# A later start for the seven-slot weight ring, and the softmax division on VectorE instead of GpSimd

## Chip, cores and metric

One Trainium2 chip, eight cores, no traffic between them: each core computes 256 of the 2048 tokens from the whole weights. The metric is the device time of the slowest core in microseconds.

## What is computed

One layer of a streaming encoder in float32, cut here to what matters:

```
h    = concat(meta_tokens, x)                       # 16 meta tokens ahead of 2048
proj = rms_norm(h) @ w_in                           # q | k | v | g_attn | u_pool | g_pool
a    = sliding-window attention with sinks (rope(q), rope(k), v)
         # per chunk of 64: softmax over [16 meta keys | 128 band keys | sink], 16 heads, 2 key heads
p    = trailing means of u_pool over 2, 4, 8, 16 tokens, minus u_pool, @ pool_w, * pool_scale
mix  = concat(a * silu(g_attn), p * silu(g_pool))
out  = rms_norm(h + mix @ w_out)[:, 16:]
```

## The kernel before

**Units.** The weights come as 102 units of 128 x 1024 floats (512 KB each), in one fixed order: units 0 to 19 are q, k and v, 20 to 35 the attention gates, 36 to 52 the pool inputs u (with pool weights 0 at unit 49), 53 to 69 the pool gates (with pool weights 1 at unit 59), 70 to 101 the output projection, eight units for each of its four column groups. Every product is made of float32r parts: for each unit ScalarE copies the raw block to a high half `wh` (line 545), VectorE subtracts to get the low half `wl` (line 828), and TensorE multiplies with both. From unit 74 on, four further slots `xw_h`, `xw_l` make the ring of halves eight deep.

**Order.** Each engine runs one program written out by hand, a loop over the units n; small steps are hung in at fixed n. SyncE issues all weight loads (`load`, line 401) and waits in front of load n until the unit that had the same raw slot has been split (`w_low`). The raw ring has three slots (`raw`). From unit LATE on it has seven: slots 3 to 6 lie in the tile `mixed`, which until then holds the gated attention and pool outputs. So the first load into slot 3 also waits until both attention halves (`att_lo`) and all eight pool blocks (`mix_lo`, line 1018) have been split out of `mixed` (lines 405 to 408). LATE (line 134) is unit 75, hence that first load is unit 78, the first unit of the second column group.

**Attention.** Four windows of 64 queries, c = 0 to 3. Window c has its scores made after unit SCORES_AT[c] (30, 36, 44, 53; line 184). VectorE takes maxima (`maxima`, one unit later), ScalarE the exponentials (`exponentials`, line 662), VectorE the sums and their reciprocal (`sums`, line 981, two units later). GpSimd then multiplies the probabilities with the reciprocal (`divide`, line 508) in three instructions: the 16 meta columns of eight blocks into `p_meta`, and the 128 band columns of four blocks, twice, in place. TensorE transposes the result five and eight units after the scores (`probs`), ScalarE and VectorE split it (`p_h`, `p_l`, `pr`), ScalarE spreads the meta part into `pm` (`meta_blocks`), and `attend` (three matmuls, the last with `pm`, line 1378) follows eight and eleven units after the scores.

**Pooling.** For each tile j of u, VectorE evacuates `u_buf` (line 934), GpSimd makes the window sums (line 504), VectorE the difference `dif` (line 950), ScalarE its high half `dif_h` and VectorE its low half `dif_l` (line 955). The pool products of unit 49 and of unit 59 wait for four `dif_l` each.

The order of two steps on ScalarE is needed below: at unit 40 it first copies `dif_h` of tile 0 and then makes `pm` for window 0, second key head.

```
LATE = AT_OUT - AT_OUT % RAW_RING + 2 * RAW_RING          # line 134: 75
...
if n == LATE + RAW_RING:                                  # line 405: unit 78
    sp.wait_ge(att_lo, TILES)
    sp.wait_ge(mix_lo, U_TILES)
```

Of the kernel before, what the change touches and what calls it, by code (L numbers as in the profile page):

```python
# [19 lines left out]
ALU = mybir.AluOpType  # L20
# [17 lines left out]
KVH = 2  # L38
PAIRS = HEADS // 2
PPK = PAIRS // KVH  # L40
BAND = 2 * CHUNK
KEYS = BAND + META
WINDOWS = TOK // CHUNK
# [54 lines left out]
AT_Q1, AT_OUT = AT["q", 1, PAIRED], AT["out", 0, 0]  # L98
# [12 lines left out]
RAW_RING, W_RING = 3, 4  # L111
# [19 lines left out]
    return n - LAST_SLOTS + 1  # L131


LATE = AT_OUT - AT_OUT % RAW_RING + 2 * RAW_RING


def raw_slot(n):
    if n < EARLY:
        return n % EARLY_RING
    return n % RAW_RING if n < LATE else (n - LATE) % EARLY_RING  # L140

# [9 lines left out]
def raw_freed_by(n):  # L151

    return max(m for m in range(n) if RAW_SLOTS[m] == RAW_SLOTS[n]) + 1
# [30 lines left out]
SCORES_AT = (30, 36, 44, 53)  # L184
# [20 lines left out]
def build(nc, x_t, x_halo_t, x_own, weights, gain, sinks, pool_scale, fgain, rope_c, ident_c, mask_c, out):  # L205
    ctx = ExitStack()
    with ctx:
        def sb(name, shape, dt=F32, where=ctx):
            return where.enter_context(nc.sbuf_tensor(name, shape, dt))

        def sem(name):
            return ctx.enter_context(nc.semaphore(name))
# [71 lines left out]
        p_meta = sb("p_meta", [P, 2, PAIRS, META])  # L284
# [18 lines left out]
        stat = sb("stat", [P, 2, 7, PAIRS])  # L303
# [28 lines left out]
        s_done, s_chain, max_ready, exp_done, r_ready, p_norm = (  # L332
            sem("s_done"), sem("s_chain"), sem("max_ready"), sem("exp_done"), sem("r_ready"), sem("p_norm"))
# [14 lines left out]
        def prob(c):  # L348
            return (prob_a, prob_b)[c % 2]

        def fin_at(t, i):
            return fin[:, t, i:i + 1]
# [8 lines left out]
        def first_unit(k, g):  # L361
            return 2 * (k // 2) + g
# [11 lines left out]
        def history(j):  # L374
            return 2 << (j // 2)

        def pool_tile_sums(j):

            return sum(i // 2 + 1 for i in range(j + 1))
# [20 lines left out]
        def _(sp):  # L400
            def load(n):
                if n >= EARLY_RING:

                    sp.wait_ge(w_low, raw_freed_by(n))
                if n == LATE + RAW_RING:

# [9 lines left out]
            for n in range(FIRST, AT_Q1):  # L416
                kind, _, i = SEQUENCE[n]
                if kind == "kv":
                    sp.dma_start(halo_t[:, ts(i, HALO_STEP), :], x_halo_t[i]).then_inc(halo_in[i], 16)
                else:  # L420
                    sp.dma_start(xt[:, 2 * i:2 * i + 2, :], x_t[i]).then_inc(x_in[i], 16)
                load(n)
# [32 lines left out]
        @block.gpsimd  # L455
        def _(pool):
            nc.gpsimd.memset(half_c[:], -0.5).then_inc(zeroed, 1)
            nc.gpsimd.memset(s_a[:], 0.0).then_inc(zeroed, 1)
            nc.gpsimd.memset(ones[:], 1.0).then_inc(zeroed, 1)

            nc.gpsimd.memset(vm_hl[:, :, 1, :].bitcast(F32), 0.0).then_inc(zeroed, 1)

            for i in range(1, HALO_STEPS):
                if i > 1:
                    pool.wait_ge(x_sums, i - 1)
                pool.wait_ge(halo_sq, i + 1)
                first = halo_t[:, 0:HALO_STEP, :] if i == 1 else halo_sum[:]
                nc.gpsimd.tensor_tensor(halo_sum[:], first, halo_t[:, ts(i, HALO_STEP), :], ALU.add).then_inc(x_sums, 1)
            pool.wait_ge(zeroed, 1)
            pool.wait_ge(x_ms, 2)  # L470
            nc.gpsimd.tensor_tensor(nrm[:, 1, :], nrm[:, 0, :], half_c[:], ALU.pow).then_inc(rstd_ready, 1)
            pool.wait_ge(rstd_ready, 1)
            nc.gpsimd.tensor_copy(wide[:], nrm[:, 1, :].unsqueeze(2).broadcast_to([P, 1 + TILES, P])
                                  ).then_inc(rstd_wide, 1)
            pool.wait_ge(const_in, 16 * N_CONST)

            def by_token(m):
                return nrm[:, 1, :].unsqueeze(2).unsqueeze(3).broadcast_to([P, 1 + TILES, m, HALF])

            def turned(i, m):  # L480
                return rope[:, :, ts(i, HALF)].unsqueeze(2).broadcast_to([P, 1 + TILES, m, HALF])

            def blocks(a):
                return rope_k[:, a, :, :].rearrange("p t (v s d) -> p s t v d", v=KVH, s=2)
            nc.gpsimd.tensor_tensor(rope_k[:, 0, :, :].rearrange("p t (g d) -> p t g d", d=HALF), turned(0, 2 * KVH),
                                    by_token(2 * KVH), ALU.mult).then_inc(k_scaled, 1)
            for s in range(2):

                nc.gpsimd.tensor_tensor(blocks(1)[:, s], turned(1 + s, KVH), by_token(KVH), ALU.mult
                                        ).then_inc(k_scaled, 1)  # L490

            def window_sums(j):

                pool.wait_ge(f_evac, FEATURE_NO["u", j] + 1)
                if j > 0:

                    pool.wait_ge(dif_ready, j)
                src, lo = u_buf[:, j % 2, :], HIST - history(j)
                for k in range(j // 2 + 1):
                    d = 1 << k  # L500
                    if k > 0:
                        pool.wait_ge(u_sum, (pool_tile_sums(j - 1) if j else 0) + k)
                    dst = (s_a, s_b)[k % 2]
                    nc.gpsimd.tensor_tensor(dst[:, lo + d:UCOLS], src[:, lo:UCOLS - d], src[:, lo + d:UCOLS],
                                            ALU.add).then_inc(u_sum, 1)
                    src, lo = dst, lo + d

            def divide(c):

                pool.wait_ge(r_ready, c + 1)  # L510
                def scaled(dst, js, ks):
                    src = prob(c)[:, js, ks]
                    nc.gpsimd.tensor_tensor(dst, src, stat[:, c % 2, 5, js].unsqueeze(2).broadcast_to(list(src.shape)),
                                            ALU.mult).then_inc(p_norm, 1)
                scaled(p_meta[:, c % 2, :, :], slice(0, PAIRS), slice(BAND, KEYS))
                for v in range(KVH):
                    js = slice(PPK * v, PPK * (v + 1))
                    scaled(prob(c)[:, js, 0:BAND], js, slice(0, BAND))

            for n in range(UNITS):  # L520
                for c in range(WINDOWS):
                    if n == SCORES_AT[c] + 2:
                        divide(c)
                for j in range(U_TILES):
                    if n == U_END[j] + 1:
                        window_sums(j)


            pool.wait_ge(fg_in, 16)
            for c in range(OUTS - 1):  # L530
                for t in range(TILES):
                    pool.wait_ge(h_sq, TILES * c + t + 1)
                    nc.gpsimd.tensor_tensor(h[:, t, ts(c, BANK)], h[:, t, ts(c, BANK)], fg[:, ts(c, BANK)], ALU.mult  # L533
                                            ).then_inc(h_gain, 1)
            for t in range(TILES):

                pool.wait_ge(f_ms, t + 1)
                nc.gpsimd.tensor_tensor(fin_at(t, F_RSTD), fin_at(t, F_MS), half_c[:, 0:1],
                                        ALU.pow).then_inc(f_r, 1)
# [277 lines left out]
        def _(dve):  # L817
            tt, tsc, stt = nc.vector.tensor_tensor, nc.vector.tensor_scalar, nc.vector.scalar_tensor_tensor
# [94 lines left out]
            def keys_low():  # L913
                dve.wait_ge(k_hi, 1)
                for (dst, src), (high, _) in zip(key_parts(kwin_l), key_parts(kwin_h)):
                    last = tt(dst, src, high.bitcast(F32), ALU.subtract)
                last.then_inc(k_lo, 1)
# [63 lines left out]
            def sums(c):  # L981
                st = stat[:, c % 2]
                dve.wait_ge(exp_done, c + 1)
                tt(st[:, 2, :], st[:, 2, :], st[:, 4, :], ALU.add).then_inc(s_chain, 1)
                dve.wait_ge(s_chain, 3 * (c + 1) + 1)
                nc.vector.reciprocal(st[:, 5, :], st[:, 2, :]).then_inc(r_ready, 1)

            def own_block():

                dve.wait_ge(const_in, 16 * N_CONST)  # L990
                for r in range(2):
                    rows = ts(r, DH)
                    nc.vector.tensor_reduce(blk[rows, :], ident[rows, rows].rearrange("p (j m) -> p j m", j=PPK), AX_X,
                                            ALU.add).then_inc(blk_ready, 1)
# [57 lines left out]
            for k in range(FIRST):  # L1052
                input_low(k)
                for g in range(2):
                    n, cols = first_unit(k, g), ts(k % 2, BANK)
# [61 lines left out]
            for i, (t, cols) in enumerate(LAST_PIECES):  # L1117
                c = OUTS - 1
# [10 lines left out]
                n = c + sum(s == t for s, _ in LAST_PIECES[:i])  # L1129
# [405 lines left out]
```

## Time and profile before

| | us |
|---|---|
| median of 2 runs | 333.88 (332.52 to 335.24) |
| profiled execution, its own time | 334.01 |
| its span (slowest core, core 2) | 332.1 |
| spans of the eight cores | 327.4 to 332.1 |
| TensorE busy | 317.9 (96%) |
| VectorE busy | 228.7 (69%) |
| ScalarE busy | 194.5 (59%) |
| GpSimd busy | 48.1 (14%) |

The span runs from a core's first instruction to its last; the execution's own time is 1.9 us longer. A matmul's end is modelled: 512 columns are shown as 0.39 us, though the next one starts 0.227 us later. An idle time in square brackets stands ahead of the instruction that ends it, with what released it.

### The profile page before, as it was taken

How to read it: one execution, taken by the hardware profiler on the slowest of the kernel's cores; microseconds unless marked ns; L12 is line 12 of the kernel's file. 1: busy time of each engine (PE TensorE's matmuls, PEld its weight loads, DVE VectorE, ACT ScalarE, POOL GpSimd, SP SyncE). 2: the span in 40 equal slices, each digit the busy share in tenths (PEclk: the TensorE clock that was granted, in tenths of full speed). 3: DMA queues.
4: the chain of work that ended last, by engine and by line, in shares of the span. 5: the costliest groups of instructions: out<-in, count | busy, mean ns of one | idle time of the engine just before them, and what ended most of it. 6: DMA issues, size and time to landing. Idle time of an engine off the chain costs nothing. (4 is left out here: it accounts for less than half of the span.)

```text
span 332.1 us, 4964 instructions; the slowest of 8 cores (327.4 to 332.1 us)
## 1 busy us (share of the span) xinstructions
PE 317.9 (96%) x1854; PEld 280.5 (84%) x1854; DVE 228.7 (69%) x349; ACT 194.5 (59%) x367; POOL 48.1 (14%) x56
## 2 busy tenths in 40 slices
PE   6999999999999999999999999999996999999990
PEld 4888888888889899999999888888885888888890
DVE  1777957569999897677768759898841778744112
ACT  4778765974564768557646777964522666534122
POOL 0000222400000211411646220000000030301200
PEclk9999999999999999999999999999999899999997
DMA  7999899372858674545364335757628999900043
GB/s 198 268 333 327 268 332 335 121 228 94 228 180 237 192 239 135 182 133 159 126 170 178 102 103 182 197 204 266 200 81 232 304 336 296 322 29 0 0 128 126
DMA packets 20344, 64.52 MB, mean 194 GB/s; under 512 B 2784, under 2 KB 3552, under 8 KB 19936
## 3 DMA queue, kind: packets, MB, share of 16 engines
q1 hardware_dynamic: 20176, 64.19, 61.5%
q8 instruction: 15, 0.25, 0.3%
q14 instruction: 9, 0.07, 0.1%
q10 hardware_dynamic: 144, 0.01, 0.0%
HBM read 62.10 MB, written 2.10 MB: 193 GB/s over the span
## 5 line engine op out<-in xcount | busy, mean ns | idle before, releaser
L828 DVE TENSOR_TENSOR wl<-raw,wh 128x1024 fp32r<-128x1024 f32 x62 | 78.7, 1270 | 28.3 <-ACT wh L545 28.2
L1252 PE MATMUL ps<-act,wh 128*128 128x512 f32 x256 | 90.8, 398 | 0.2 <-DVE wl L828 0.2
L545 ACT ACTIVATE wh<-raw 128x1024 fp32r<-128x1024 f32 (+1 forms) x68 | 69.0, 1021 | 27.2 <-DMA raw<-in_weights 16.2
L1253 PE MATMUL ps<-act,wl 128*128 128x256 f32 x256 | 72.1, 282 | 0.0
L1252 PEld LDWEIGHTS ps<-act,wh 128*128 128x128 f32 x256 | 48.2, 188 | 11.0 <-DVE wl L828 0.4
L1253 PEld LDWEIGHTS ps<-act,wl 128*128 128x128 f32 x256 | 48.4, 189 | 0.1
L1151 PE MATMUL ps<-act,wl 128*128 128x258 f32 (+3 forms) x128 | 36.9, 288 | 0.0
L1153 PE MATMUL ps<-act,wh 128*128 128x258 f32 (+3 forms) x128 | 36.5, 285 | 0.0
L1152 PE MATMUL ps<-act,wh 128*128 128x258 f32 (+3 forms) x128 | 36.4, 284 | 0.0
L1151 PE MATMUL ps<-wh,mix_l 128*128 128x512 f32 (+1 forms) x72 | 27.2, 378 | 2.7 <-DVE wl L828 2.7
L1152 PE MATMUL ps<-wh,mix_h 128*128 128x512 f32 (+1 forms) x72 | 27.0, 375 | 0.0
L1153 PE MATMUL ps<-wl,mix_h 128*128 128x512 f32 (+1 forms) x72 | 26.8, 372 | 0.0
L1152 PE MATMUL ps<-xw_h,mix_h 128*128 128x512 f32 (+1 forms) x72 | 26.3, 366 | 0.0
L1151 PE MATMUL ps<-xw_h,mix_l 128*128 128x512 f32 (+1 forms) x72 | 26.3, 366 | 0.0
L1153 PE MATMUL ps<-xw_l,mix_h 128*128 128x512 f32 (+1 forms) x72 | 26.3, 366 | 0.0
L1152 PEld LDWEIGHTS ps<-act,wh 128*128 128x128 f32 x128 | 24.2, 189 | 0.0
L1151 PEld LDWEIGHTS ps<-act,wl 128*128 128x128 f32 x128 | 24.1, 188 | 0.0
L1153 PEld LDWEIGHTS ps<-act,wh 128*128 128x128 f32 x128 | 24.1, 188 | 0.0
L533 POOL TENSOR_TENSOR h<-h,fg 128x512 f32<-128x512 f32 x6 | 7.6, 1291 | 104.6 <-ACT h_squares L724 104.6
L828 DVE TENSOR_TENSOR wl<-mixed,wh 128x1024 fp32r<-128x1024 f32 x9 | 12.6, 1425 | 11.9 <-ACT wh L545 11.9
L1151 PEld LDWEIGHTS ps<-wh,mix_l 128*128 128x128 f32 x72 | 13.9, 193 | 5.5 <-DVE wl L828 3.1
L545 ACT ACTIVATE wh<-h 128x1024 fp32r<-128x1024 f32 (+1 forms) x13 | 12.9, 993 | 8.7 <-DMA h<-in_weights 4.5
(184 smaller groups left out, 635.3 us busy)
## 6 DMA issues: line engine op xcount, KB each, us to landing
raw<-in_weights SPq DMA_DIRECT2D x72, 512.0 KB, 4.5
mixed<-in_weights SPq DMA_DIRECT2D x15, 512.0 KB, 8.1
h<-in_weights SPq DMA_DIRECT2D x11, 512.0 KB, 14.5
xt<-in_x_own SPq DMA_DIRECT2D x2, 1024.0 KB, 16.3
h<-in_x_own SPq DMA_DIRECT2D x4, 512.0 KB, 7.0
out<-h SPq DMA_DIRECT2D x8, 256.0 KB, 3.1
raw<-in_weights SPq DMA_DIRECT2D x6, 256.0 KB, 6.0
xt<-in_x_t SPq DMA_DIRECT2D x6, 256.0 KB, 13.4
```

What stands on the lines that cost most here:

```text
L533: nc.gpsimd.tensor_tensor(h[:, t, ts(c, BANK)], h[:, t, ts(c, BANK)], fg[:, ts(c, BANK)], ALU.mult).then_inc(h_gain, 1)
L545: return nc.scalar.activation(dst, src, ACT.Copy, scale=scale)
L828: tt(split_slot(n, wl, xw_l), raw_buf(n), split_slot(n, wh, xw_h).bitcast(F32), ALU.subtract).then_inc(w_low, 1)
L1151: mm(out_ap, x_l, y_h, start=first, stop=False)
L1152: mm(out_ap, x_h, y_h, start=False, stop=False)
L1153: return mm(out_ap, x_h, y_l, start=False, stop=last)
L1252: mm(ps[:, bank, :], w_h, act[:, k, :, NEAR:COLS], start=k == 0, stop=False)
L1253: return mm(ps[:, bank, 0:TOK], w_l, act_h[:, k, NEAR:COLS], start=False, stop=k == KT - 1)
```

## The change

LATE becomes unit 78, so units 75 to 80 use the three slots of `raw`, and the first load into `mixed` is that of unit 81. The three multiplications of each window leave GpSimd and follow the reciprocal in VectorE's `sums`; a wait of VectorE for its own reciprocal comes with them.

```diff
-LATE = AT_OUT - AT_OUT % RAW_RING + 2 * RAW_RING
+LATE = AT_OUT - AT_OUT % RAW_RING + 3 * RAW_RING
...
-            def divide(c):
-
-                pool.wait_ge(r_ready, c + 1)
-                def scaled(dst, js, ks):
-                    src = prob(c)[:, js, ks]
-                    nc.gpsimd.tensor_tensor(dst, src, stat[:, c % 2, 5, js].unsqueeze(2).broadcast_to(list(src.shape)),
-                                            ALU.mult).then_inc(p_norm, 1)
...
             for n in range(UNITS):
-                for c in range(WINDOWS):
-                    if n == SCORES_AT[c] + 2:
-                        divide(c)
...
                 nc.vector.reciprocal(st[:, 5, :], st[:, 2, :]).then_inc(r_ready, 1)
+                dve.wait_ge(r_ready, c + 1)
+
+                def scaled(dst, js, ks):
+                    src = prob(c)[:, js, ks]
+                    tt(dst, src, st[:, 5, js].unsqueeze(2).broadcast_to(list(src.shape)), ALU.mult).then_inc(p_norm, 1)
+                scaled(p_meta[:, c % 2, :, :], slice(0, PAIRS), slice(BAND, KEYS))
+                for v in range(KVH):
+                    js = slice(PPK * v, PPK * (v + 1))
+                    scaled(prob(c)[:, js, 0:BAND], js, slice(0, BAND))
```

In the rows of order below, line numbers are those of the kernel that the row is from; the changed one is shorter, so its line 813 is line 828 of before, 976 is the new multiplication, 1024 is 1030, 1028 is 1034, 919 is 934 and 935 is 950.

SyncE's queue before, from the load of the last norm's gain `fg` on, which stands behind the load of unit 70:

```order
L446 DMA fg<-in_fgain 128x2048 [waits s_done]
L409 DMA raw<-in_weights 128x1024 [waits w_low] x7
L409 DMA mixed<-in_weights 128x1024 [waits mix_lo,att_lo,w_low]
L409 DMA mixed<-in_weights 128x1024 [waits w_low] x3
L409 DMA raw<-in_weights 128x1024 [waits w_low] x3
```

And the same place now:

```order
L446 DMA fg<-in_fgain 128x2048 [waits s_done]
L409 DMA raw<-in_weights 128x1024 [waits w_low] x10
L409 DMA mixed<-in_weights 128x1024 [waits mix_lo,att_lo,w_low]
L409 DMA mixed<-in_weights 128x1024 [waits w_low] x3
L409 DMA raw<-in_weights 128x1024 [waits w_low] x3
```

Three loads (units 78, 79, 80) moved ahead of the wait for `mix_lo` and `att_lo`; the order of the units is the same.

VectorE before, around the reciprocal of window 1 (loop position 38), from the sums of the probabilities to the first `dif` of the pooling:

```order
L984 TENSOR_TENSOR stat<-stat 128x8 [waits exp_done]
L986 RECIPROCAL stat<-stat 128x8 [waits s_chain]
L828 TENSOR_TENSOR wl<-raw,wh 128x1024 [waits w_high]
L1002 TENSOR_TENSOR pr<-ps,pr 64x128 [waits pm_ready,pr_hi]
L1004 TENSOR_TENSOR p_l<-ps,p_h 128x512 [waits pt_hi]
L1030 TENSOR_TENSOR att<-ps,pv_low 64x256 [waits pv_low_moved]
L1030 TENSOR_TENSOR att<-ps,pv_low 64x256
L1034 SCALAR_TENSOR_TENSOR mixed<-att,mixed 128x4x64 [waits g_silu,pv_added]
L934 TENSOR_TENSOR u_buf<-ps,rstd_row 128x258 [waits unit_done]
L828 TENSOR_TENSOR wl<-raw,wh 128x1024 [waits w_high]
L950 SCALAR_TENSOR_TENSOR dif<-s_a,u_buf 128x256 [waits u_sum]
```

And now:

```order
L971 RECIPROCAL stat<-stat 128x8 [waits s_chain]
L976 TENSOR_TENSOR p_meta<-prob_b,stat 128x128 [waits r_ready]
L976 TENSOR_TENSOR prob_b<-prob_b,stat 128x4x128 x2
L813 TENSOR_TENSOR wl<-raw,wh 128x1024 [waits w_high]
L996 TENSOR_TENSOR pr<-ps,pr 64x128 [waits pm_ready,pr_hi]
L998 TENSOR_TENSOR p_l<-ps,p_h 128x512 [waits pt_hi]
L1024 TENSOR_TENSOR att<-ps,pv_low 64x256 [waits pv_low_moved]
L1024 TENSOR_TENSOR att<-ps,pv_low 64x256
L1028 SCALAR_TENSOR_TENSOR mixed<-att,mixed 128x4x64 [waits g_silu,pv_added]
L919 TENSOR_TENSOR u_buf<-ps,rstd_row 128x258 [waits unit_done]
L813 TENSOR_TENSOR wl<-raw,wh 128x1024 [waits w_high]
L935 SCALAR_TENSOR_TENSOR dif<-s_a,u_buf 128x256 [waits u_sum]
```

Three instructions stand between the reciprocal and everything that followed it, down to `dif`; nothing else on VectorE changes places. GpSimd loses its twelve multiplications and nothing else.

## Rows read from the trace of the kernel before

**Rows 1.** The page, its second part: TensorE's granted clock in 40 slices of 8.3 us.
```profile
PEclk9999999999999999999999999999999899999997
```
**Rows 2.** Spans and mean granted clock of three cores.
```profile
core 2: 332.1 us, clock 0.989
...
core 4: 330.5 us, clock 0.993
...
core 6: 330.6 us, clock 0.995
```
**Rows 3.** SyncE's waits on core 2: line, releaser, us in total, times, longest.
```profile
SPq L408 <- DVE mix_l L1018: 9.4, 1, 9.4
```
**Rows 4.** Timeline of core 2, units 75 to 78: start us, us, engine, line, operation, idle before.
```profile
240.32 1.23 DVE L828 TENSOR_TENSOR xw_l<-raw,xw_h 128x1024 fp32r<-128x1024 f32 x1 [0.47 <-ACT xw_h L545]
...
248.53 0.42 DVE L1018 TENSOR_TENSOR mix_l<-mixed,mix_h 128x256 fp32r<-128x256 f32 x1
...
249.05 2.10 SPq L409 DMA_DIRECT2D mixed<-in_weights  x4
...
254.25 1.06 ACT L545 ACTIVATE wh<-mixed 128x1024 fp32r<-128x1024 f32 x1 [6.90 <-DMA mixed<-in_weights]
...
253.53 0.39 PE L1153 MATMUL ps<-xw_l,mix_h 128*128 128x512 f32 x1
256.62 0.74 PE L1151 MATMUL ps<-wh,mix_l 128*128 128x512 f32 x1 [2.70 <-DVE wl L828]
...
260.14 0.39 PE L1153 MATMUL ps<-wl,mix_h 128*128 128x512 f32 x1
```
**Rows 5.** Timelines of cores 4 and 6, TensorE, first matmul of unit 78.
```profile
256.56 0.50 PE L1151 MATMUL ps<-wh,mix_l 128*128 128x512 f32 x1 [0.94 <-DVE wl L828]
...
256.58 0.50 PE L1151 MATMUL ps<-wh,mix_l 128*128 128x512 f32 x1 [1.08 <-DVE wl L828]
```
**Rows 6.** GpSimd's line 513 (ns min/median/max) and VectorE's groups by form, one row.
```profile
L513 POOL TENSOR_TENSOR prob_b<-prob_b,stat x4: 1038/1040/1040, 133.2 to 195.1; 128x512 f32<-128x512 f32 x4
...
L513 POOL TENSOR_TENSOR p_meta<-prob_b,stat x2: 402/838/1275, 131.9 to 193.8; 128x128 f32<-128x128 f32 x2
...
L1057 DVE TENSOR_TENSOR wl<-raw,wh 128x512 fp32r<-128x512 f32 x6 | 4.1, 689 | 3.8 <-ACT wh L545 3.8
```
**Rows 7.** Timeline of core 2, VectorE, window 1, and one undisturbed L1034 later.
```profile
131.63 0.20 DVE L986 RECIPROCAL stat<-stat 128x8 f32<-128x8 f32 x1
...
134.77 0.70 DVE L1034 SCALAR_TENSOR_TENSOR mixed<-att,mixed 128x256 f32<-128x256 f32 x1
...
135.73 1.30 DVE L828 TENSOR_TENSOR wl<-raw,wh 128x1024 fp32r<-128x1024 f32 x1
136.95 0.41 DVE L950 SCALAR_TENSOR_TENSOR dif<-s_a,u_buf 128x256 f32<-128x256 f32 x1
...
146.72 0.43 DVE L1034 SCALAR_TENSOR_TENSOR mixed<-att,mixed 128x256 f32<-128x256 f32 x1
```
**Rows 8.** Timeline of core 2, ScalarE and TensorE, from `dif_h` to `attend`.
```profile
137.40 0.42 ACT L545 ACTIVATE dif_h<-dif 128x256 fp32r<-128x256 f32 x1 [2.31 <-DVE dif L950]
137.72 1.27 ACT L545 ACTIVATE pm<-pr,blk 128x128 fp32r<-128x128 f32 x4
...
139.94 0.39 PE L1378 MATMUL ps<-pm,vm_hl 128*128 128x512 f32 x1
```
**Rows 9.** Timeline of core 6, the same `pm` and `attend`.
```profile
140.09 1.27 ACT L545 ACTIVATE pm<-pr,blk 128x128 fp32r<-128x128 f32 x4
...
141.41 0.50 PE L1378 MATMUL ps<-pm,vm_hl 128*128 128x512 f32 x1
```
**Rows 10.** Timeline of core 2, VectorE, behind the reciprocals of windows 0, 2 and 3.
```profile
116.78 2.06 DVE L828 TENSOR_TENSOR wl<-raw,wh 128x1024 fp32r<-128x1024 f32 x1
...
162.79 1.27 DVE L828 TENSOR_TENSOR wl<-raw,wh 128x1024 fp32r<-128x1024 f32 x1 [2.29 <-ACT wh L545]
...
196.56 1.23 DVE L828 TENSOR_TENSOR wl<-raw,wh 128x1024 fp32r<-128x1024 f32 x1 [2.85 <-ACT wh L545]
```

More of the change, by code:

```diff
@@ L506, in window_sums @@
                     src, lo = dst, lo + d
-            def divide(c):
-                pool.wait_ge(r_ready, c + 1)
-                def scaled(dst, js, ks):
-                    src = prob(c)[:, js, ks]
-                    nc.gpsimd.tensor_tensor(dst, src, stat[:, c % 2, 5, js].unsqueeze(2).broadcast_to(list(src.shape)),
-                                            ALU.mult).then_inc(p_norm, 1)
[L515 to L518, printed above, removed]
             for n in range(UNITS):
-                for c in range(WINDOWS):
-                    if n == SCORES_AT[c] + 2:
-                        divide(c)
                 for j in range(U_TILES):
```

## The prediction

> **What bounds the kernel now.** I read the page's shares and clock first, then the cores, then the queue's waits, then the timelines of the two places that the change touches. TensorE is busy for 96% of the span, so only gaps in its own stream can cost or give time. The reader should see in the clock row that it stays at the full level (2.4 GHz) up to one slice, the 32nd, from 257 to 266 us, which has an 8 where all others but the last have a 9 [rows 1]. The cores are not equal: core 2 is the slowest at 332.1 us and has the lowest clock, cores 4 and 6 follow at 330.5 and 330.6 [rows 2]. The metric is the slowest core, so a gain on core 2 counts only down to the next one.
>
> The gap behind that 8 is on core 2 at unit 78. Its weights are the first that go into `mixed`, and SyncE waits 9.4 us in front of them for the last `mix_l` [rows 3]. That `mix_l` starts at 248.53; the load goes out at 249.05 and lands at 254.25, where ScalarE's copy begins; VectorE makes the low half, and TensorE, which had started its last matmul of unit 77 at 253.53, goes on at 256.62 after 2.70 us of idle time [rows 4]. Cores 4 and 6 stop at the same place for 0.94 and 1.08 us [rows 5].
>
> **The change: the ring.** It takes three loads past that wait. No load now waits for more than before: 78, 79 and 80 wait for the splits of 75, 76 and 77, and 81 inherits the wait for `mix_l`, which it stood behind anyway. The second of the four `xw_l` of units 74 to 77, unit 75's, runs from 240.32 to 241.55 [rows 4], so load 78 leaves at 241.6, not 249.05. From issue to the first matmul it took 256.62 - 249.05 = 7.6 us; that gives 249.2, and TensorE wants the unit at 253.8. It is 4.6 us early, and the landing would have to be that much slower to be felt. Load 80 leaves behind unit 77's split, which ends as `mix_l` starts, at 248.6, and is usable at 256.2; a unit is 12 matmuls of 0.227 us, 2.72 us, so it is wanted at 253.8 + 5.4 = 259.2. Load 81 leaves when the old 78 did and is wanted three units later, at 261.9. So this gap should go on every core, and nothing that I see is late next in this stage.
>
> What the gap costs, on core 2: from 253.53 to 260.14 TensorE starts nine matmuls. Nine steps of 0.227 are 2.0 us, it took 6.6, so 4.6 us are lost [rows 4]: about 2.9 as the gap itself, 1.7 because the eight matmuls after it ran at the low level (1.2 GHz), 0.44 us apart. On cores 4 and 6 the mean clock shows no such loss [rows 2]; there I count the idle time plus 0.3 us, because the idle time is counted from the modelled end of the matmul before and the first one afterwards is itself longer (0.50): 1.2 and 1.4 us. Without the gap the three spans are 332.1 - 4.6 = 327.5, 330.5 - 1.2 = 329.3 and 330.6 - 1.4 = 329.2. The metric falls by 2.8 us, not by 4.6.
>
> **The change: the division.** It takes 0.40 + 2 x 1.04 = 2.5 us per window from GpSimd, which is idle enough that this gives nothing by itself [rows 6]. It adds three instructions to VectorE. The trace has no VectorE instruction with a reciprocal spread along its columns. The nearest row, two float32 operands of 128 x 512 from SBUF, is 0.69 us [rows 6]; the 128-column one must lie between a quarter of that, 0.17, and GpSimd's 0.40, and I take 0.25. That is 0.25 + 2 x 0.69 = 1.63, less 0.08 for each of the two overlaps (VectorE's next instruction starts 0.08 us before the end of the last: 135.73 + 1.30 against 136.95 [rows 7]), 1.5 us with the wait for the reciprocal. As bounds I keep 1.4 and GpSimd's own 2.5. A loss of nothing is possible only where VectorE waits anyway.
>
> Four windows, place by place:
>
> - Windows 2 and 3 (reciprocals shortly ahead of 162.79 and 196.56): VectorE then sits idle for 2.29 and 2.85 us until ScalarE has the next `wh` [rows 10]. 1.5 us fit in. Cost 0. Were that cover gone, 1.5 us would fall on `wl`, and the rings would carry it.
> - Window 0: VectorE is full. But while GpSimd multiplies, VectorE's `wl` takes 2.06 us at 116.78 [rows 10] against 1.23 in the undisturbed row at 196.56, so 0.8 of the 1.5 comes back at once. What remains delays the split of unit 36 and with it load 39. I cost it at 0 to 0.2 us, as the next `wl` waits for ScalarE, and keep 1.5 as the upper end (the whole of it passed on through load 39).
> - Window 1 is where it counts. Behind the reciprocal at 131.63, in VectorE's order, stand `wl`, `pr`, `p_l`, two `att`, the gating, `u_buf`, another `wl` and `dif` at 136.95 [rows 7]; all move by 1.5 us. Some comes back, because GpSimd no longer runs beside them: the gating at 134.77 took 0.70 against 0.43 at 146.72, and `wl` 1.30 against 1.23 [rows 7], together with smaller bits 0.4. So `dif` moves by 1.1. ScalarE stands waiting for it: 2.31 us idle, then `dif_h` at 137.40, and right behind it the four copies of `pm`, until 137.72 + 1.27 = 138.99 [rows 8]. TensorE needs `pm` for the third matmul of `attend`, at 139.94 on core 2. `pm` would be ready at 140.1 and the matmul can start 0.05 later (as on core 6, where `pm` ends at 141.36 and the matmul starts at 141.41 [rows 9]): core 2 loses 0.2 to 0.3 us. Core 6 already waits there: it loses the full 1.1.
>
> GpSimd's window sums move too: those of tile 4 stood behind the division of window 2 and can now run beside VectorE's three products. The rows show what such a meeting costs: the same `p_meta` product took 0.40 us undisturbed and 1.27 beside `wl` [rows 6]. The Trainium skill (page "SBUF — State Buffer", section "Who interferes with whom") says that a VectorE instruction with two SBUF inputs contends with a GpSimd instruction that reads SBUF, and that the loser stands still for the whole instruction. It thus speaks against the move at window 2, where by it VectorE's products could end 0.9 us later, past the 0.8 us of idle time that is left there, and the sum would be up to 0.1 us more; I estimate this from the durations above and leave it out. By the rows, the 2.29 us cover it and the sum has 0.
>
> **The sum.** Core 2: 327.5 + 0.3 = 327.8. Core 4, whose slack at `attend` I take to be like core 2's: 329.3 + 0.3 = 329.6. Core 6: 329.2 + 1.1 = 330.3. The slowest is core 6, and 330.3 + 1.9 (time around the span: 334.01 - 332.1) is 332.2 us. The profiled execution stands 0.1 us above the median of the two runs (333.88), so the forecast is 1.7 us, 0.5%, under it.
>
> **Rivals.**
>
> 1. *The full gain.* VectorE's products cost TensorE nothing, because the reciprocal comes a little earlier or core 6's late `pm` was chance. Then cores 4 and 6 end at 329.3: 331.2 us. For it: core 2 has about 0.9 us between `pm` and its matmul. Against it: 1.1 is more than 0.9, and on core 6 there is none.
> 2. *No gain.* Load 78 goes out early but its data come late, or another core's start decides: 334.0 us. For it: TensorE's gap ended with a transfer, and eight cores read at once. Against it: 4.6 us of spare time.
> 3. *Slower.* The delay at window 0 is passed on through load 39 to the maxima of window 1, so that `dif` on a core like 6 comes 1.5 + 1.1 = 2.6 us later. The gap in front of the third matmul of `attend` then is over 2.7 us, which on core 2 at unit 78 was the gap after which TensorE's clock fell to the low level; by that same price, 1.7 us, it falls here too. 329.2 + 2.6 + 1.7 + 1.9 = 335.4 us. It decides from a gap of about 2.7 us; cores 4 and 6 had 0.9 and 1.1 without a drop. For it: ScalarE already stands waiting for `dif`. Against it: each step has to pass its delay on in full.
> 4. *The change doesn't do what it says:* the order rows rule that out for both parts.
>
> **How the numbers follow.** Forecast (332.2, give or take 0.6) 0.5; full gain (331.2, down to 330 if the cores start more evenly) 0.22; no gain (333 to 334.3) 0.17; slower (335.4 and more) 0.11. A range from 330.2 to 334.3 holds the first three nearly whole and leaves out the last, some 0.14 in all. The high end of the products (2.5 us each instead of 1.5) adds 1.0 to core 6 and gives 333.2, inside it. A measurement of this kernel can tell about 2% from no change, 6.7 us: faster than 327.2 needs a core that starts earlier than any here, 0.03; slower than 340.6 needs several clock drops, 0.03; within, 0.94.
>
> **What would show it.** Right: no wait of TensorE for `wl` at unit 78 on any core, the first `mixed` load being unit 81's, no 8 in the 32nd slice of the clock; three products on VectorE of 0.2 to 0.4 and twice 0.6 to 0.7 us behind each reciprocal; idle time of VectorE behind windows 2 and 3 shorter by 1.5 us; `dif` of tile 0 some 1.1 us later against `attend`, and on some core a wait for `pm` at line 1378 of up to 1.5 us. Wrong: a wait at units 79 to 82, products over 1 us, a wait of TensorE between 118 and 132 us (window 0), or at unit 49 or 59 for `dif_l`; or a slowest core that is late from the start of the kernel, which I have not costed.

## The result, and the profile after

The changed kernel takes 332.81 us (median of 35 runs), the kernel before beside it 334.45 us (34 runs): a ratio of 0.9939, 95% interval 0.9926 to 0.9953. The forecast of 332.2 us and its range hold. The profiled execution took 331.83 us with a span of 329.6 us, 2.2 us around it. In some runs of a kernel some cores, on one die or on both, show a lower clock than the rest (cores 2 to 5 in the first run of `division_alone`), and every time below is the median of the runs within 1.5% of that kernel's fastest.

The page of the changed kernel, three of its lines (busy time of the engines, then TensorE's granted clock in 40 slices):

```profile
span 329.6 us, 4964 instructions; the slowest of 8 cores (328.3 to 329.6 us)
PE 316.3 (96%) x1854; PEld 279.2 (85%) x1854; DVE 233.6 (71%) x361; ACT 194.0 (59%) x367; POOL 35.3 (11%) x44
PEclk9999999999999999999999999999999999999997
```

The page is that of core 1, the slowest. The 8 of the 32nd slice [rows 1] is gone, on the other cores too (none shows a fall of the granted clock before its last unit ends), and the eight cores, whose spans lay 4.7 us apart (327.4 to 332.1), now lie within 1.3 us. VectorE has 12 instructions more, GpSimd 12 less.

**The ring.** Timeline of core 2 around unit 78, from SyncE's queue (SPq), VectorE and TensorE; it answers to [rows 4]:

```profile
240.64 6.65 SPq L409 DMA_DIRECT2D raw<-in_weights  x3
...
247.42 1.78 SPq L409 DMA_DIRECT2D mixed<-in_weights  x4
```

```profile
246.85 0.42 DVE L1012 TENSOR_TENSOR mix_l<-mixed,mix_h 128x256 fp32r<-128x256 f32 x1
247.19 1.22 DVE L813 TENSOR_TENSOR wl<-raw,wh 128x1024 fp32r<-128x1024 f32 x1
```

```profile
252.78 0.39 PE L1147 MATMUL ps<-xw_l,mix_h 128*128 128x512 f32 x1
253.01 0.39 PE L1145 MATMUL ps<-wh,mix_l 128*128 128x512 f32 x1
```

The loads of units 78 to 80 go into `raw` from 240.64 on; the first into `mixed` is unit 81's, at 247.42, behind `mix_l`. The low half of unit 78 is ready at 247.19 + 1.22 = 248.41. TensorE takes it at 253.01, 0.23 us behind the last matmul of unit 77: 4.6 us to spare, and no idle time.

**The division in window 1.** Core 2 again, VectorE, ScalarE, TensorE; the rows answer to [rows 7, 8]. The last row is core 1's, the slowest:

```profile
130.89 0.20 DVE L971 RECIPROCAL stat<-stat 128x8 f32<-128x8 f32 x1
131.13 0.29 DVE L976 TENSOR_TENSOR p_meta<-prob_b,stat 128x128 f32<-128x128 f32 x1
131.34 1.28 DVE L976 TENSOR_TENSOR prob_b<-prob_b,stat 128x512 f32<-128x512 f32 x2
...
137.41 0.42 DVE L935 SCALAR_TENSOR_TENSOR dif<-s_a,u_buf 128x256 f32<-128x256 f32 x1
```

```profile
137.87 0.42 ACT L530 ACTIVATE dif_h<-dif 128x256 fp32r<-128x256 f32 x1 [3.54 <-DVE dif L935]
138.19 1.26 ACT L530 ACTIVATE pm<-pr,blk 128x128 fp32r<-128x128 f32 x4
```

```profile
139.50 0.50 PE L1372 MATMUL ps<-pm,vm_hl 128*128 128x512 f32 x1 [0.17 <-ACT pm L530]
...
141.22 0.50 PE L1372 MATMUL ps<-pm,vm_hl 128*128 128x512 f32 x1 [1.01 <-ACT pm L530]
```

From the reciprocal to `dif` it is 137.41 - 130.89 = 6.5 us, where it was 136.95 - 131.63 = 5.3. ScalarE stands 3.54 us in front of `dif_h` instead of 2.31, `pm` follows, and every core waits for it: 0.17 to 1.01 us.

**What a unit takes.** TensorE counts up when it has finished a unit. From one count to the next, over the eight cores of a profiled execution:

| kernel | unit 42 (with the second attend of window 0) | unit 60 | unit 78 | landing of the last four stores |
|---|---|---|---|---|
| before | 4.11 on six, 4.44, 4.63 | 3.22 to 3.26 | 2.72 to 7.31 | 3.1 to 3.2 |
| changed | 4.54 to 5.39 | 2.80 | 2.72 | 3.8 to 4.5 |

Two columns were in no step of the prediction as something that moves: unit 60, 0.42 to 0.46 us shorter on every core, and the landing (the median time of a core's four last stores from issue to arrival), 0.7 to 1.3 us longer on every core.

**Unit 60** begins at window 2. GpSimd on core 1, before and then changed:

```profile
160.99 2.04 POOL L513 TENSOR_TENSOR prob_a<-prob_a,stat 128x512 f32<-128x512 f32 x2
162.98 1.61 POOL L504 TENSOR_TENSOR s_a<-u_buf 128x263 f32<-128x263 f32 x1
```

```profile
161.75 0.63 POOL L504 TENSOR_TENSOR s_a<-u_buf 128x263 f32<-128x263 f32 x1 [7.69 <-DVE dif L935]
162.45 1.15 POOL L504 TENSOR_TENSOR s_b<-s_a 128x261 f32<-128x261 f32 x1
```

Before, the window sums of tile 4 stood behind the division; now they start as soon as `dif` of tile 3 is there. That brings `dif` of tile 5, for which ScalarE stands waiting, and all that ScalarE does behind it, about 0.9 us earlier against TensorE, up to `wl` of unit 60. Of this wait, before (core 1), nothing is left:

```profile
PE ps L1252 <- DVE wl L828: 0.2, 1, 0.2
```

**The last stores.** Each core writes its last 1 MB in four stores at the very end. Core 6, before and then changed: the four stores leaving, the bandwidth of microseconds that follow (last number, GB/s), the median from issue to landing.

```profile
325.34 1.80 SPq L451 DMA_DIRECT2D out<-h  x4
...
326.00:327.00 1.00, 0.00 (x0) 0.00 (x0) 0.00 (x0) 0.15 (x1) 0.00 (x0) 1.00 0.83 309
327.00:328.00 1.00, 0.00 (x0) 0.00 (x0) 0.00 (x0) 0.00 (x0) 0.00 (x0) 0.83 1.10 326
328.00:329.00 1.00, 0.00 (x0) 0.00 (x0) 0.00 (x0) 0.00 (x0) 0.00 (x0) 0.50 1.00 324
...
out<-h SPq DMA_DIRECT2D x4, 256.0 KB, 3.2
```

```profile
323.02 1.80 SPq L451 DMA_DIRECT2D out<-h  x4
...
324.00:325.00 1.00, 0.00 (x0) 0.00 (x0) 0.00 (x0) 0.00 (x0) 0.00 (x0) 0.81 1.08 356
325.00:326.00 1.00, 0.00 (x0) 0.00 (x0) 0.00 (x0) 0.00 (x0) 0.00 (x0) 0.50 1.09 219
326.00:327.00 1.00, 0.00 (x0) 0.00 (x0) 0.00 (x0) 0.00 (x0) 0.00 (x0) 0.50 1.02 281
327.00:328.00 1.00, 0.00 (x0) 0.00 (x0) 0.00 (x0) 0.00 (x0) 0.00 (x0) 0.50 0.76 141
...
out<-h SPq DMA_DIRECT2D x4, 256.0 KB, 3.9
```

Before, core 7 issued the same stores at 322.82, 2.5 us from core 6; now at 322.87, 0.15 from it. In the kernel before, the gap at unit 78 was longer on one core of each pair (0 and 1, 2 and 3, 4 and 5, 6 and 7), by 2.5, 4.6, 0.8 and 1.4 us; together with what the cores had lost before it, that kept the two of a pair 2.5 to 3.4 us apart.

### The profile page after: what moved, and what is told of

The parts are those of the page before. It is cut to its first block, busy times and chain, and to the rows that moved or that the text cites. A ratio compares the mean times of both kernels' runs of the same rounds, so it can differ in the third digit from the quotient of the medians.

```text
span 329.6 us, 4964 instructions; the slowest of 8 cores (328.3 to 329.6 us)
## 1 busy us (share of the span) xinstructions
PE 316.3 (96%) x1854; PEld 279.2 (85%) x1854; DVE 233.6 (71%) x361; ACT 194.0 (59%) x367; POOL 35.3 (11%) x44
## 4 chain that ended last, share of the span: by engine, by line
PE 85%; issue 4%; DMA 3%; ACT 3%; SPq 2%; DVE 1%; ACTq 0%; POOLq 0%; POOL 0%; DVEq 0%
PE ps L1246 18%; PE ps L1145 14%; PE ps L1147 14%; PE ps L1146 14%; PE ps L1247 9%; DMA h<-in_weights 3%; PE ps L1208 2%; PE ps L1209 1%; SPq L415 1%; PE ps L1172 1%; PE ps L1176 1%; PE ps L1171 1%; PE ps L1345 1%; PE ps L1356 1%; PE ps L1344 1%
## 5 line engine op out<-in xcount | busy, mean ns | idle before, releaser
L813 DVE TENSOR_TENSOR wl<-raw,wh 128x1024 fp32r<-128x1024 f32 x65 | 83.2, 1283 | 28.3 <-ACT wh L530 28.2
L530 ACT ACTIVATE wh<-raw 128x1024 fp32r<-128x1024 f32 (+1 forms) x71 | 71.9, 1024 | 29.9 <-DMA raw<-in_weights 24.3
L1146 PE MATMUL ps<-wh,mix_h 128*128 128x512 f32 (+1 forms) x72 | 26.3, 365 | 0.0
L1145 PE MATMUL ps<-wh,mix_l 128*128 128x512 f32 (+1 forms) x72 | 26.3, 365 | 0.0
L813 DVE TENSOR_TENSOR xw_l<-raw,xw_h 128x1024 fp32r<-128x1024 f32 x10 | 12.2, 1224 | 11.6 <-ACT xw_h L530 11.6
L530 ACT ACTIVATE xw_h<-raw 128x1024 fp32r<-128x1024 f32 x10 | 10.6, 1062 | 12.9 <-PE ps L1147 7.5
L813 DVE TENSOR_TENSOR wl<-h,wh 128x1024 fp32r<-128x1024 f32 x11 | 13.4, 1223 | 5.1 <-ACT wh L530 5.0
```

The source lines that it names most:

```text
L530: return nc.scalar.activation(dst, src, ACT.Copy, scale=scale)
L813: tt(split_slot(n, wl, xw_l), raw_buf(n), split_slot(n, wh, xw_h).bitcast(F32), ALU.subtract).then_inc(w_low, 1)
L1145: mm(out_ap, x_l, y_h, start=first, stop=False)
L1146: mm(out_ap, x_h, y_h, start=False, stop=False)
```

## The experiments

My theory after the result: the ring gives the whole gain; the products of window 1 take part of it back through `dif`, `dif_h` and `pm`; taking the division of window 2 off GpSimd gives 0.43 us at unit 60; and the stores of a pair that ends together take another part back.

**One part alone.** `ring_alone` is the kernel before with one line changed:

```
-LATE = AT_OUT - AT_OUT % RAW_RING + 2 * RAW_RING
+LATE = AT_OUT - AT_OUT % RAW_RING + 3 * RAW_RING
```

> The kernel before with the ring's part of the change alone: seven raw slots from unit 78 on, the division stays on GpSimd. My theory (the ring gives the whole gain, VectorE's products take 0.4 to 1.3 us of it back at unit 42, GpSimd's relief gives 0.42 us at unit 60): no wait of TensorE for wl at unit 78, no wait for pm at unit 42 on six of the cores (0.3 to 0.5 us on the other two, as before), but TensorE's wait for wl at unit 60 (0.2 to 0.5 us) is there again. The sum for the slowest core is the profiled 331.8 us of the changed kernel, less 0.8 to 1.3, plus 0.4: 331.0 to 331.5, a ratio to the kernel before of about 0.992. Rival 1 (the products cost the metric nothing, since the slowest core is slow from its start): the same ratio as the whole change, 0.994, with no change at unit 42. Rival 2 (the division's move is itself worth something, and part of the gain is its): a smaller gain than the whole change, 0.996 or more, and on some core a wait left at unit 78.

Measured: 331.75 us, ratio 0.9934 (0.9909 to 0.996). Unit 78 takes 2.72 us on all cores, unit 42 4.11 on seven and 5.16 on one, unit 60 3.23 to 3.28 again. The core with 5.16, core 4, shows both waits in its list of waits (us in total, times, longest):

```profile
PE ps L1378 <- ACT pm L545: 0.8, 1, 0.8
...
PE ps L1252 <- DVE wl L828: 0.2, 1, 0.2
```

The time is 0.25 us above the range that was expected. By its ratio the ring alone has the gain of the whole change, 0.9934 against 0.9939, which the intervals do not tell apart; the units do. Unit 42 did change and no wait is left at unit 78, so rivals 1 and 2 fall in the units. In the ratio rival 2 is not excluded by this run alone, since its 0.996 is the end of the interval; the next one bears on it.

`division_alone` is the changed kernel with that line as before.

> The changed kernel with the ring's part undone: three raw slots until unit 81, VectorE multiplies. My theory: TensorE waits for wl at unit 78 again, 0.9 to 2.9 us on the cores whose mix_l ends late, with a fall of the granted clock where the gap is over about 2.7 us; at unit 42 the wait for pm stands as in the changed kernel (0.2 to 1.0 us), at unit 60 no wait. On the slowest core of before (332.1 us span) that is +0.3 to +1.0 at unit 42 and -0.4 at unit 60: a ratio of 1.000 to 1.002. Rival 1 (products cost nothing): 0.999, by the 0.4 us at unit 60. Rival 2 (the move of the division is worth part of the gain): 0.997 or less.

Of this execution only cores 0, 1, 6 and 7 are read: unit 42 took 4.57 to 4.63, unit 60 2.80, unit 78 up to 4.37. It was run again for a time:

> The changed kernel with the ring's part undone, once more, for a time beside the kernel before. By the units of its first profile: TensorE waits at unit 78 again on one core of most pairs (up to 4.6 us lost on a core whose gap is over 2.7 us), unit 42 takes 4.5 to 5.4 us instead of 4.11 (plus 0.4 to 1.3), unit 60 2.80 instead of 3.24 (minus 0.4), and because the gap drives the cores of a pair 2 us and more apart, their last stores land in 3.1 to 3.2 us each. Theory: the division's move alone changes the slowest core by 0 to +0.9 us, a ratio of 1.000 to 1.003. Rival (the move has a part in the gain): 0.997 or less.

Measured: 334.57 us, ratio 1.0011 (0.9977 to 1.0045): the division's move by itself gives nothing that the interval, 0.8 us down to 1.5 us up, would show. Unit 42 takes 4.55 to 5.21, unit 60 2.80, unit 78 up to 5.66. The pairs are 1.3 to 3.4 us apart; the expected landing of 3.1 to 3.2 was met within 0.1 us by the two over 2 us (3.1 to 3.3) and not by the two at 1.3 and 1.5 us (3.3 to 3.8).

**Where the gain at unit 60 comes from.** `ring_sums_first` adds to `ring_alone` that GpSimd does its division of window 2 behind, not ahead of, the window sums due at the same unit:

```
 for c in range(WINDOWS):
-    if n == SCORES_AT[c] + 2:
+    if n == SCORES_AT[c] + 2 and c != 2:
         divide(c)
 for j in range(U_TILES):
     if n == U_END[j] + 1:
         window_sums(j)
+if n == SCORES_AT[2] + 2:
+    divide(2)
```

> The ring's part alone, and on GpSimd the window sums of tile 4 stand ahead of the division of window 2 (at the same place of the loop they stood behind it). VectorE gets nothing more to do. My theory (the 0.42 us at unit 60 came back because the sums of tile 4 no longer stood behind the division): the sums of tile 4 start right behind dif of tile 3, at about 160 instead of 163 us, dif of tile 5 comes about 1.2 us earlier, and TensorE's wait at unit 60 goes (a unit of 2.80 instead of 3.22 us) with the division still on GpSimd; the ratio is about 0.0012 below that of the ring alone, near 0.991. Rival (it came back because GpSimd's products no longer disturb VectorE's and ScalarE's work at window 2): the wait at unit 60 stays at 0.2 to 0.5 us and the ratio is that of the ring alone.

Measured: 332.23 us, ratio 0.9955 (0.9923 to 0.9987). Unit 60 takes 2.80 on all cores, with the division still on GpSimd: it was the order on GpSimd, and the rival falls. Unit 49, the pool product, grew at the same time from 2.87 to 3.81 us. GpSimd, VectorE and TensorE on core 1:

```profile
161.28 0.61 POOL L504 TENSOR_TENSOR s_a<-s_b 128x257 f32<-128x257 f32 x1
...
162.22 3.02 POOL L513 TENSOR_TENSOR prob_a<-prob_a,stat 128x512 f32<-128x512 f32 x2
```

```profile
162.34 2.00 DVE L830 TENSOR_TENSOR wl<-raw,wh 128x1024 fp32r<-128x1024 f32 x1 [2.29 <-ACT wh L547]
164.26 1.26 DVE L957 TENSOR_TENSOR dif_l<-dif,dif_h 128x256 fp32r<-128x256 f32 x1
```

```profile
165.62 0.36 PE L1153 MATMUL ps<-dif_h,wl 128*128 128x256 f32 x1 [0.70 <-issue]
```

The division now runs beside `wl`, which takes 2.00 us where 1.22 is undisturbed, and beside `dif_l`, 1.26 instead of 0.42; unit 49 starts its products 0.1 us after that `dif_l` ends. The units add up to -0.43 + 0.94 = +0.5 us, and the medians, 332.23 and 331.75, are 0.5 apart, but the intervals of the two ratios overlap widely, so the price rests on the units. I had not expected it; the expected ratio, near 0.991, was missed.

**Why `pm` is late.** `pm_first` is the changed kernel with one step of ScalarE moved:

```
+if n == PROBS_AT[0, 1] + 2:
+    meta_blocks(0, 1)
 for j in range(U_TILES):
     if n == POOLED_HIGH_AT[j]:
         pooled_high(j)
 for (c, v), at in PROBS_AT.items():
-    if n == at + 2:
+    if n == at + 2 and (c, v) != (0, 1):
         meta_blocks(c, v)
```

> The changed kernel, with ScalarE's order changed at one place: the four copies of pm for the second attend of window 0 stand ahead of dif_h of tile 0, not behind it. My theory (pm is late at unit 42 only because ScalarE stands at dif_h, which waits for VectorE's dif behind the products of window 1): the wait for pm goes on every core, the unit takes 4.1 us instead of 4.5 to 5.4, and the time falls by the 0.8 to 1.3 us that the slowest cores lose there: about 331.0, a ratio of 0.991. Rival 1 (pm waits for VectorE's own pr, which the products delay as well): the wait stays, at least by half, and the time is that of the changed kernel, 0.994. Rival 2 (the wait goes but the time does not, since a later wait or a core's late start takes its place): the unit is 4.1 us on all cores, the ratio 0.993 to 0.994.

Measured: 331.54 us, ratio 0.9942 (0.991 to 0.9973). Unit 42 takes 4.11 us on all eight cores, unit 60 2.80. Rival 1 falls. In the ratio rival 2 could stand, so it was run beside the changed kernel:

> ScalarE makes the four copies of pm ahead of dif_h at that one place, as before, now beside the changed kernel itself. Theory: unit 42 is 4.11 us and unit 60 2.80 on all cores, 0.4 to 1.3 us of TensorE's time less per core than in the changed kernel; of that the metric sees what the start of the cores and the meeting of the last stores (0 to 1.9 us) leave: a median 0.3 to 1.0 us below that of the changed kernel. Rival (the end is set by the meeting, which a gain on all cores does not change): the same median within 0.3 us, though unit 42 is short.

Measured: 331.71 us, ratio 0.9926 (0.9891 to 0.9962), against 332.55 us and 0.9944 for the changed kernel on the same chip. The medians are 0.8 us apart, as expected; the intervals of the ratios overlap, so this rests on the medians and on the units (4.11 and 2.80 on all cores once more).

`one_product_more` goes the other way, with one more VectorE instruction ahead of the products of window 1 (shortened):

```
+if c == 1:
+    twice = prob(c)[:, 0:PPK, 0:BAND]
+    tt(twice, twice, twice, ALU.max).then_inc(s_extra, 1)
+    dve.wait_ge(s_extra, 1)
 dve.wait_ge(r_ready, c + 1)
```

> The changed kernel with one more VectorE instruction of 128 x 512 (a maximum of a tile with itself, which leaves the values as they are) ahead of the products of window 1. It takes 0.69 us less the overlap, 0.6. Theory (dif of tile 0 stands behind the products in VectorE's order, and pm behind dif_h in ScalarE's): dif and pm come 0.6 us later and TensorE's wait for pm grows by 0.6: unit 42 of 5.1 to 6.0 us on all cores, where it was 4.5 to 5.4. Rival (VectorE has room there and the wait for pm has another cause, such as ScalarE's own copies): unit 42 stays at 4.5 to 5.4.

Measured, one run: 334.30 us. Unit 42 takes 5.12 to 5.75 us on six cores, and 7.77 and 7.87 on cores 0 and 2: these two missed the expectation, on the long side. The shortest wait for `pm` rose from 0.17 to 0.74 us, 0.57 for an instruction of 0.64 less the overlap. Core 2 (the wait; then three stretches with length, TensorE busy, granted clock, DMA share, GB/s):

```profile
143.27 0.50 PE L1377 MATMUL ps<-pm,vm_hl 128*128 128x512 f32 x1 [1.95 <-ACT pm L531]
```

```profile
135.00:141.00 6.00, 6.00 (x52) 1.00 0.52 174
144.70:147.00 2.30, 2.30 (x12) 0.50 0.29 55
148.00:155.00 7.00, 7.00 (x57) 1.00 0.49 156
```

Behind the wait of 1.95 us the granted clock is 0.50, the low level of 1.2 GHz, for over 2 us. Core 6, with a wait of 1.36, kept its full clock.

**Window by window.** `late_windows` has the ring, with the division on GpSimd in windows 0 and 1 and on VectorE in windows 2 and 3 (shortened; VectorE's products count on a semaphore of their own, on which TensorE waits for them):

```
+ON_POOL = (0, 1)
...
+for c in ON_POOL:
+    if n == SCORES_AT[c] + 2:
+        divide(c)
...
+if c in ON_POOL:
+    return
 dve.wait_ge(r_ready, c + 1)
```

> The ring's part whole, and the division moved to VectorE in windows 2 and 3 alone; GpSimd keeps it in windows 0 and 1. Theory (the loss at unit 42 is that of window 1, the gain at unit 60 that of window 2): unit 42 takes 4.11 us on most cores, with a wait for pm of up to 0.8 us on one or two as in the kernel before, and unit 60 takes 2.80 on all. Rival (the loss at unit 42 comes from the move as a whole, such as another state of the rings): unit 42 of 4.5 us and more on all cores. In the time the meeting of the last stores (up to 1.9 us) covers part of it: a ratio of 0.990 to 0.994.

Measured: 331.21 us, ratio 0.99 (0.9863 to 0.9936). Unit 42 takes 4.11 us on seven cores and 4.71 on one, unit 60 2.80 on all. So the loss comes with windows 0 and 1, the gain with windows 2 and 3; that it is window 1's and window 2's, `one_product_more` and `ring_sums_first` show. This kernel has the lowest median of all, 1.3 us under the changed kernel's and 0.5 under `ring_alone`'s, but it ran on another chip and the intervals of the ratios overlap, so that it is the fastest is not shown.

**The last stores.** The changed kernel was run once more with a forecast for its pairs:

> The changed kernel as it is, once more, beside the next one on the same chip. From the six profiles so far I read: two cores that belong together (0 and 1, 2 and 3, 4 and 5, 6 and 7) whose last matmuls end within about 1.2 us of each other write their last outputs more slowly (median landing of the four last stores 3.4 to 4.5 us), and where they end 1.8 us or more apart the landing is 3.1 to 3.2. Theory (the last stores of a pair meet): every pair of this run obeys that, whatever the gap comes to here; unit 42 is 4.5 to 5.4 us long and unit 60 2.80 on all cores. Rival 1 (the longer landing belongs to the changed kernel, not to the meeting): about 4 us on every core, however far apart a pair ends. Rival 2 (the stores of all eight cores meet, not those of a pair): landing follows the spread of all eight, and a pair that is apart while other pairs are close is slow too. Ratio to the kernel before 0.993 to 0.995.

Measured: 332.55 us, ratio 0.9944 (0.9919 to 0.9969); unit 42 4.54 to 5.39, unit 60 2.80. Cores 0 and 1, then 4 and 5: issue and landing.

```profile
321.04 1.80 SPq L451 DMA_DIRECT2D out<-h  x4
out<-h SPq DMA_DIRECT2D x4, 256.0 KB, 3.2
323.03 1.80 SPq L451 DMA_DIRECT2D out<-h  x4
out<-h SPq DMA_DIRECT2D x4, 256.0 KB, 3.1
...
323.07 1.80 SPq L451 DMA_DIRECT2D out<-h  x4
out<-h SPq DMA_DIRECT2D x4, 256.0 KB, 4.6
323.59 1.79 SPq L451 DMA_DIRECT2D out<-h  x4
out<-h SPq DMA_DIRECT2D x4, 256.0 KB, 4.1
```

Core 1's stores left at the same time as core 4's, as far as times from each core's own start can be compared, and landed in 3.1 us; core 4, half a microsecond from its partner, took 4.6. Rivals 1 and 2 fall. The three pairs that were 0.15 to 1.02 us apart landed in 3.4 to 4.6 us, 0.1 above the expected 4.5, and the pair at 2.0 us in 3.1 to 3.2. Over the 44 pairs of the eleven profiled executions with whole stores (before, changed, nine of the runs):

| issue of the two cores apart | pairs | landing |
|---|---|---|
| up to 1.24 us | 21 | 3.3 to 4.6, the slower core 4.0 or more in each |
| 1.3 to 1.5 us | 2 | 3.3 to 3.8 |
| 1.7 to 1.8 us | 2 | 3.2 to 3.4 |
| 1.9 us and more | 19 | 3.1 to 3.3 |

In the three executions with the gap at unit 78 the pairs were 1.3 to 4.8 us apart; in the seven with the late ring and no fall of the clock at unit 42, 0.15 to 2.6: without the gap pairs meet more often, not always. No run set the distance of a pair on purpose.

`half_stores` is the changed kernel with half as much in the last four stores:

```
-sp.dma_start(out[ts(t, P), ts(c, BANK)], h[:, t, ts(c, BANK)]).then_inc(stored, 16)
+cols = slice(c * BANK, c * BANK + (BANK if t < TILES - 1 else BANK // 2))
+sp.dma_start(out[ts(t, P), cols], h[:, t, cols]).then_inc(stored, 16)
```

> The changed kernel, but of each of the last four stores (256 KB) only the left half of the columns is written; half of the second token tile's output is left out. Theory (two cores' last stores share one path): a pair that ends together now moves 1 MB where it moved 2, as much as one core alone in the kernel before, so the median landing is 2.4 to 3.2 us on every core, however close the pair ends, and from the last matmul to the end takes 7.0 to 7.8 us, not 8.8. Rival (a fixed cost at the end of the changed kernel, or of each store): the landing stays above 3.6 us on most cores.

Measured, one run: 330.65 us; the landing is 2.0 on six cores and 2.3 and 2.4 on cores 0 and 1. A fixed cost falls. The stores were quicker than I had expected, as was the end (6.2 to 6.6 us from the last unit), and no pair was closer than 0.9 us, so this run shows only that the landing goes with the bytes; that closeness goes with a longer landing is shown by the table, and that the pair shares one path stays an inference from it.

## Why the prediction was right, and where its steps were not

**Ring: right, in mechanism and size.** Forecast 4.6, 1.2 and 1.4 us for cores 2, 4 and 6; unit 78 went from 7.31, 3.97 and 4.14 to 2.72, that is by 4.6, 1.25 and 1.4. Nothing came late behind it.

**Products and windows 0, 2, 3: right.** 0.29 and 1.28 us for the three products, where 0.25 and 1.30 (twice 0.69, less an overlap) were estimated. No wait of TensorE followed in these windows. With the products in window 0, load 39 left 1.5 us later against TensorE, which is that term's upper end. Little of it was passed on: the earliest reciprocal of window 1 came 0.2 us later (8.0 instead of 8.2 us before TensorE's count of unit 41), the median over all cores of these executions 0.1. Rival 3 needed the delay whole. In window 2 the products met GpSimd's sums, core 1:

```profile
161.95 0.57 DVE L976 TENSOR_TENSOR p_meta<-prob_a,stat 128x128 f32<-128x128 f32 x1
162.44 1.71 DVE L976 TENSOR_TENSOR prob_a<-prob_a,stat 128x512 f32<-128x512 f32 x2
164.21 1.49 DVE L813 TENSOR_TENSOR wl<-raw,wh 128x1024 fp32r<-128x1024 f32 x1
```

They took 0.57 and 1.71 us, 0.7 more, and `wl` behind them started with no idle time ahead of it. The Trainium skill (page "SBUF — State Buffer", section "Who interferes with whom") says that a VectorE instruction with two SBUF inputs contends with a GpSimd instruction that reads SBUF. The trace agrees that the meeting costs time: `ring_sums_first` shows it the other way round, where VectorE's `dif_l` loses 0.84 us beside GpSimd's products, and there it reached TensorE.

**Window 1: the mechanism right, the term per core mis-sized.** `dif` moved by 1.2 us against the estimated 1.1, and `pm` was the wait; `pm_first`, `one_product_more` and `late_windows` show both links. But the wait does not belong to a core: I gave core 2 0.3 and core 6 1.1 us more; unit 42 grew by 0.43 on core 2, 1.14 on core 4, 0.44 on core 6 and 1.28 on core 1, and in the second run of the same kernel other cores had the long ones. The traces show what sets it: from the reciprocal of window 1 to `dif` it is 6.5 us on every core of both runs of the changed kernel (5.3 on every core before), but the reciprocal itself comes 7.1 to 8.0 us before TensorE's count of unit 41, and the later it comes, the longer unit 42 is (before: 6.7 to 8.2; core 6, at 6.9, was one of two late ones, and at 7.7 in the run after). Why it is late on some cores was not tried and stays open.

**Missed: "idle enough that this gives nothing by itself", a term put at nothing.** The division's 2.5 us on GpSimd were costed by that engine's idle share. I had seen that the sums of tile 4 stood behind it, and weighed only whom they would disturb, not who waits for them. Unit 60 gave back 0.42 to 0.46 us on every core.

**Missed: the sum itself.** It took the end as untouched once the gap was gone. The cores of a pair had been 2.5 to 3.4 us apart, to a good part by the gap; in the profiled run after they are 0.15 to 0.46 apart, their last stores meet, and from the last unit to the end takes 1.0 to 1.5 us more on every core.

**Missed: the starts.** Cores 4 and 6 had lost 1.5 and 0.9 us more than in the run after by unit 36. I carried that over as if it were theirs.

Together for core 6, which I had at 330.3: 330.6 - 0.9 (start) + 0.44 (unit 42) - 0.45 (unit 60) - 1.42 (unit 78) + 1.04 (end) = 329.3, measured 329.4. The steps that it had wrong took off 0.9 (start), 0.7 (unit 42) and 0.45 (unit 60) and added 1.0 (end). The slowest core was core 1, which the prediction did not name: 330.4 before, with 2.2 us of idle time at unit 78, and 329.6 now. That 332.2 us lies 0.6 from the measured 332.8 is therefore in part luck; the ring's term is not.

**Rivals.** The full gain fell with unit 42. No gain fell: the data were 4.6 us early. Slower did not happen, but half of its mechanism is real: one more product, and two cores lose the clock. My figure for the point where that decides, 2.7 us, was wrong: the clock fell behind waits of 1.86 and 1.95 us.

## What to carry to other kernels

When a gap goes that only some cores had, ask what their lateness kept apart: here, in the profiled run, their last stores met and took back 1 us of each core. When work leaves an idle engine, follow what stood behind it in that engine's order to the one that waits for it. And move such work stage by stage: the same three instructions gained in one window and lost in another, and the split version has the lowest median.

## What was not expected of the hardware

- The last writes of a pair's two cores are slower when they coincide: 256 KB stores land in 3.1 to 3.3 us when the partner is 1.9 us or more away and in up to 4.6 when it is close; core 6 moved 309 to 326 GB/s in the three fullest microseconds alone, and 356, 219 and 281 beside its partner. The Trainium skill (page "HBM Reference", section "Specifications (TRN2)") says that the two cores of a domain share its bandwidth, about 358 GB/s for each when both stream. The trace agrees that it is the partner that matters; over these three microseconds the rate was 285 on average beside it and 320 alone, both below that figure, and the measurement decides.
- The length of a gap does not decide alone whether the granted clock falls: 1.86 and 1.95 us at unit 42 were followed by the low level, while a gap of 2.2 us at unit 78 on core 1 of the kernel before lengthened that unit by only 2.5 us (5.26 instead of 2.72), and 2.7 us on core 2 by 4.6; in `division_alone_again`, 2.62 us at unit 78 on core 1 lengthened it by 2.9 with no fall. What else decides stays open.
